# A decoder step with expert retrieval: five tiles by dense product instead of six, in passes of two and three

## The chip, the cores and the metric

The kernel runs on one core of a Trainium2 chip. The metric is the device time of one execution in microseconds; the profile gives the span from the first to the last instruction of one profiled execution. The engines are TensorE (PE in the rows, its weight loads PEld), VectorE (DVE), ScalarE (ACT), GpSimd (POOL) and SyncE (SP), whose queue issues DMAs. All DMAs of the core share 16 DMA engines.

## The reference

One decoder layer over 1024 prompt tokens and 64 sampled ones (8 sequences of 8). A mixer (attention and a recurrence) comes first, then a retrieval of single-neuron experts (PEER), then a gated addition and a last norm. The part that matters here:

```python
def block(xb):                                   # xb: tokens x 1024
    q = (xb @ wq).reshape(blk, PEER_HEADS, PEER_QDIM)
    ...
    expert = e1 * N_KEYS + e2                    # 8 heads x 16 of 16384 experts
    gate = jax.nn.softmax(sc, axis=-1)
    act = gelu(einsum('td,thkd->thk', xb, u_tab[expert]))
    return einsum('thk,thkd->td', gate * act, v_tab[expert])
```

Each token picks 8 x 16 = 128 of 16384 experts. The first table (`u_tab`, 64 MB) gives a dot product per pick, the second (`v_tab`, 64 MB) a row that is added to the token's output with a weight.

## The kernel before

The tokens lie in nine tiles of 128 rows: tiles 1 to 8 are the prompt, tile 0 holds the 64 sampled tokens, two half-sets of 64 slots on 128 partitions. The mixer half of the program ends near 2170 us; it has done the dot products of tiles 0 to 3 already. The expert half, from `expert_half` (line 1782) on, does the rest. Every row of the first table is gathered: GpSimd issues an indirect DMA of 128 rows x 4 KB = 512 KB (`gather`, line 334) into one of 6 row buffers, VectorE multiplies and sums (line 396).

The second table's sum is made in two ways:

- **By gather**, for tiles 7, 8 and 0: 128 + 128 + 64 gathers, each followed on VectorE by `accumulate` (line 2278), which adds weight times row to the tile's rows of h in place.
- **By dense product**, for tiles 1 to 6 (`DENSE`). The weights of a tile are spread into a dense matrix of 128 tokens x 16384 experts: VectorE makes one-hot rows times weight (`weighted`, line 2290), ScalarE one-hot columns (line 2128), TensorE multiplies them (`spread`, line 1997), four tokens in a group and 32 groups in a tile; ScalarE copies the result out, and a 2 MB DMA writes it to memory (four a tile). Then TensorE runs over the whole table: 128 blocks of 128 rows (512 KB each, four buffers, `block_in`, line 1903), for each block two products of 512 columns per tile (`v_block`, line 2012). A product accumulates in a bank of 512 columns, two banks a tile; three tiles fill six of the eight banks, so six tiles take two passes. The spread weights come back in chunks of four blocks (`chunk`, line 1895, three buffers), in runs of 512 bytes. After a pass VectorE adds the banks to the tiles' rows of h (`add_dense`, line 2299), which SyncE's queue loads for it.

The order is written out by hand. VectorE goes through steps of eight gathers: steps 0 to 79 are the dot products of tiles 4 to 8 (16 steps each), steps 80 to 119 the accumulations of tiles 7, 8 and 0 (16, 16 and 8), and `TAIL` = 120 is the end of the gathers. All other work is tied to a step: `W_STEPS` says which groups are spread in which steps (count, first step, end), `V_STEPS` which steps hold the blocks of each pass, `ADD_AT` where a pass is added, `GATES` and `BEGIN` in which order and at which step the nine tiles take their gate (norm, two products, last norm, output). TensorE goes through the same steps but waits for VectorE only where it needs its result, at a group's one-hots and at a gate; in the steps between it can run ahead. SyncE's queue takes everything in one order; a load of a block waits until the buffer's block has been used.

```python
LINE = [(p, j) for p in range(EARLY, len(PARTS)) for j in range(n_slots(p) // STEP)]
TAIL = N_LINE
...
for i in range(GROUP):
    for b in range(2):
        m = t_.matmul(bank[2 * i + b][:, :], wc[:, k % 3, i * P:(i + 1) * P, r],
                      vb[:, n % 4, b * 512:(b + 1) * 512], start=(e == 0), stop=(e == NK - 1))
```

Of the kernel before, what the change touches and what calls it, by code (L numbers as in the profile page):

```python
# [11 lines left out]
P = 128  # L12
D = 1024
KD = D // P
# [4 lines left out]
ALLT = TILES + 1  # L19
# [100 lines left out]
EARLY = 4  # L120
PARTS = [("u", i) for i in range(ALLT)] + [("v", 7), ("v", 8), ("v", 0)]
DENSE = range(1, 7)
GROUP, PIECE, EB = 3, 32, 4
NPIECE = P // PIECE
# [17 lines left out]
TAIL = N_LINE  # L142
# [14 lines left out]

W_STEPS = ((96, 0, 9), (32, 17, 29), (32, 33, 45), (32, 49, 57))
V_STEPS = ((10, 60), (61, 124))

# [112 lines left out]
def layer(nc, sems, a, out, h_rows, spill, relaid):  # L273
    with ExitStack() as ctx:
# [1507 lines left out]
        def expert_half(ctx):  # L1782
# [53 lines left out]

            LATE = KD + 6

# [42 lines left out]
            def _(sp):  # L1881
# [7 lines left out]
                def chunk(n):  # L1889
                    if n % CHUNKS == 0:  # L1890
                        all_spilled(GROUP * (n // CHUNKS + 1))
                    if n >= 3:
                        sp.wait_ge(s["vb_used"], EB * (n - 2))
                    grp, k = divmod(n, CHUNKS)
                    sp.dma_start(wc[:, n % 3, :, :].rearrange("p (n t) r -> p n (t r)", t=PIECE),
                                 spill[grp * GROUP * NPIECE:(grp + 1) * GROUP * NPIECE, :, k * EB * PIECE:(k + 1) * EB * PIECE]
                                 .rearrange("n p t -> p n t")).then_inc(wc_in[n % 3], 16)

                def block_in(n):
# [5 lines left out]
                for t in range(END):  # L1905
                    if t in C_LOAD_AT:
                        c_load(sp, C_LOAD_AT[t])
                    if t == LATE_AT:
                        sp.wait_ge(s["sm_ps"], JOBS["q", ALLT - 1, 3] + 1)
                        sp.wait_ge(s["sm_ps"], JOBS["G", W_GROUPS - 1] + 1)  # L1910
                        all_spilled(len(DENSE))
                        for k in range(KD):
                            sp.dma_start(wg[:, k, :], a["ple_gate"][0, k * P:(k + 1) * P, :]).then_inc(s["late_in"], 16)
                        sp.dma_start(wi, a["ple_in"][0].rearrange("(k p) n -> p k n", p=P)).then_inc(s["late_in"], 16)
                        for i, h in ((7, h7), (8, h8), (0, h0)):
                            sp.dma_start(h, h_rows[row0(i):row0(i) + P, :]).then_inc(s["late_in"], 16)
                        sp.dma_start(g_fin, a["norm_final"].rearrange("(o n) -> o n", o=1).to_broadcast([P, D])).then_inc(s["late_in"], 16)
                        with nc.allow_non_contiguous_dma(reason="a weight per channel onto the partitions"):
                            sp.dma_start(g_ple[:, :], a["norm_ple"][0].rearrange("(k p) -> p k", p=P)).then_inc(s["late_in"], 16)
                    if ADD_AT.get(t) == 0:  # L1920
                        all_spilled(len(DENSE))
                        sp.dma_start(hs[:, 0:GROUP, :], h_rows[0:GROUP * P, :].rearrange("(n p) d -> p n d", p=P)).then_inc(s["hs_in"], 16)
                    if t == BEGIN[0]:
                        sp.wait_ge(s["idx_ready"], idx_no(ALLT - 1, 3))
                        for n in range(2):
                            sp.dma_start(ple_of(n), ple_rows(GATES[n])).then_inc(p_in[n], 16)
                    if t == BEGIN[GROUP]:
                        sp.wait_ge(s["y_ready"], GROUP)
                        sp.dma_start(hs[:, 0:GROUP, :], h_rows[GROUP * P:2 * GROUP * P, :].rearrange("(n p) d -> p n d", p=P)).then_inc(s["hs_in"], 16)
                    for n in gates_in(t, 2):  # L1930
# [31 lines left out]
            def _(pe):  # L1962
# [37 lines left out]
                def v_block(n):  # L2000
# [49 lines left out]
                for t in range(END):  # L2050
# [21 lines left out]
                    if t == FOLD_AT:  # L2072
                        pe.wait_ge(s["acc_done"], 3)
                        for b in range(2):
# [8 lines left out]
            def _(act):  # L2083
# [59 lines left out]
                def gate_rms(n):  # L2143
                    i = GATES[n]
                    r = rows_of(i)
                    if i in DENSE:
                        act.wait_ge(s["vacc_free"], (i - 1) // GROUP + 1)
                    elif i:
                        act.wait_ge(s["acc_done"], i - 6)
                    if n == 0:  # L2150
                        act.wait_ge(s["late_in"], 16 * LATE)
                    if n == LAST:
                        act.wait_ge(s["acc_done"], 3)
                    gst, junk = gst_of(n), junk_of(n)
# [91 lines left out]
            def _(dve):  # L2246
# [47 lines left out]
                def add_dense(grp):  # L2294
                    dve.wait_ge(s["vb_used"], NK * (grp + 1))
                    dve.wait_ge(s["hs_in"], 16 * (grp + 1))
                    for i in range(GROUP):
                        for b in range(2):
# [120 lines left out]
```

## Time and profile before

| what | value |
|---|---|
| median of 3 runs | 4445.88 us (4443.93 to 4446.96) |
| the profiled execution | 4446.16 us |
| its span | 4444.4 us |
| PE busy | 3377.0 us, 76% |
| DVE busy | 3097.2 us, 70% |
| POOL busy | 1810.1 us, 41% |
| ACT busy | 959.0 us, 22% |
| DMA | 1258.25 MB, mean 283 GB/s |

The page gives busy times over the whole span, first with totals, then in forty slices; windows cut them by time instead. A share of the DMA is the time that packets took, summed over the 16 engines, over 16 times the length. A product of 32-bit numbers appears as two records on TensorE, and a dot product as two on VectorE. The chain of waits is followed back from the last instruction; what stands in it is what the end waited for.

### The profile page before, as it was taken

The page shows a single profiled execution, that of the slowest core. Times are in us where ns is not written, and L with a number is a line of the kernel's source. Part 1 is how long each engine was busy: PE and PEld are TensorE (multiplying, and loading weights), DVE is VectorE, ACT ScalarE, POOL GpSimd, SP SyncE. Part 2 cuts the span into 40 slices and gives each one's busy share as a digit, 9 for nine tenths or more (in the row PEclk, how much of TensorE's full clock was granted, in tenths as well). Part 3 has the DMA queues.
Part 4 walks back from the last instruction along what each step waited for, and adds up shares of the span by engine and source line. Part 5 has one row for each costly group of instructions (what it writes and reads, how often), then busy time and mean ns, then how long its engine had stood idle before and what let it go on. Part 6 is the DMA issues. An engine that isn't in the chain of part 4 may idle for free.

```text
span 4444.4 us, 45522 instructions
## 1 busy us (share of the span) xinstructions
PE 3377.0 (76%) x15950; PEld 2728.7 (61%) x15950; DVE 3097.2 (70%) x6931; ACT 959.0 (22%) x2154; POOL 1810.1 (41%) x1503
## 2 busy tenths in 40 slices
PE   3557977686866685656476799899996998869798
PEld 2537977675865575656465477676674656546463
DVE  0234385979698868987598778788696776777751
ACT  0112121121121212021398033233250110000003
POOL 4000003323324543456233555555554665566540
PEclk8668988797887887777666899999998999989899
DMA  9313426676656886678667999999999999999970
GB/s 290 99 58 141 166 110 256 229 263 214 243 212 236 308 299 245 239 284 297 250 247 258 377 361 395 361 386 372 360 374 364 378 396 376 397 393 388 391 293 18
DMA packets 434399, 1258.25 MB, mean 283 GB/s; under 512 B 62039, under 2 KB 179319, under 8 KB 406506
## 3 DMA queue, kind: packets, MB, share of 16 engines
q0 software_dynamic: 209232, 762.41, 46.3%
q1 hardware_dynamic: 210554, 421.53, 26.5%
q10 hardware_dynamic: 14384, 71.40, 4.1%
q8 instruction: 127, 2.08, 0.2%
q14 instruction: 102, 0.84, 0.1%
HBM read 1194.11 MB, written 86.15 MB: 288 GB/s over the span
## 4 chain that ended last, share of the span: by engine, by line
DMA 18%; PE 14%; DVE 8%; ACT 4%; POOL 4%; issue 2%; ACTq 1%; SPq 0%; DVEq 0%; POOLq 0%
DMA expert_rows<-in_peer_u_dram,slot_data 9%; PE pbank L2012 8%; DMA expert_rows<-in_peer_v_dram,slot_data 8%; POOL expert_rows L334 4%; DVE expert_rows L396 3%; PE pbank L2041 3%; ACT late_sb L2128 2%; DMA v_blocks<-in_peer_v_dram 1%; DVE late_sb L2278 1%; ACT late_sb L2130 1%; PE pbank L1980 1%; PE pbank L1997 1%; ACTq L2129 1%; DVE late_sb L2290 1%; PE pbank L2047 1%
## 5 line engine op out<-in xcount | busy, mean ns | idle before, releaser
L334 POOL DMA_INDIRECT expert_rows<-in_peer_u_dram,slot_data x1088 | 1396.1, 1283 | 2227.4 <-DVE slot_data L396 1363.6
L396 DVE CUSTOM_DVE_ANT_0 expert_rows<-expert_rows,c_three 128x1024 f32<-128x1024 f32 x1088 | 1297.3, 1223 | 336.2 <-DMA expert_rows<-in_peer_u_dram,slot_data 322.9
L2012 PE MATMUL pbank<-v_blocks,w_chunks 128*128 128x512 f32 x3072 | 1394.8, 612 | 157.3 <-DMA v_blocks<-in_peer_v_dram 101.2
L2012 PEld LDWEIGHTS pbank<-v_blocks,w_chunks 128*128 128x128 f32 x3072 | 941.4, 310 | 557.6 <-issue 192.2
L2278 DVE SCALAR_TENSOR_TENSOR late_sb<-expert_rows,slot_data,late_sb 128x1024 f32<-128x1024 f32 x320 | 411.2, 1285 | 162.9 <-DMA expert_rows<-in_peer_v_dram,slot_data 156.3
L334 POOL DMA_INDIRECT expert_rows<-in_peer_v_dram,slot_data x320 | 361.8, 1130 | 221.9 <-DVE late_sb L2278 170.5
L1997 PE MATMUL pbank<-late_sb 128*128 128x128 f32 x1536 | 272.9, 338 | 86.7 <-ACT late_sb L2130 56.9
L1997 PEld LDWEIGHTS pbank<-late_sb 128*128 128x128 f32 x1536 | 249.7, 244 | 133.6 <-issue 123.1
L1077 PE MATMUL mbank<-att_sc,att_pT 128*128 128x128 f32 (+1 forms) x672 | 136.7, 388 | 235.9 <-DVE att_sc L1671 212.5
L1077 PEld LDWEIGHTS mbank<-att_sc,att_pT 128*128 128x128 f32 (+1 forms) x672 | 127.0, 292 | 243.0 <-issue 217.3
L2290 DVE TENSOR_SCALAR late_sb<-iota,slot_rows 128x128 f32<-128x128 f32 x768 | 219.5, 373 | 61.0 <-ACT slot_rows L2119 47.8
L2128 ACT ACTIVATE late_sb<-iota,slot_rows 128x128 f32<-128x128 f32 x768 | 243.4, 390 | 10.7 <-ACT weight_stage L2137 4.5
L866 PE MATMUL mbank<-aT_sb,w_ring 128*128 128x128 f32 x1536 | 195.2, 289 | 9.3 <-DMA w_ring<-relaid_weights 9.3
L866 PEld LDWEIGHTS mbank<-aT_sb,w_ring 128*128 128x128 f32 x1536 | 192.9, 207 | 9.7 <-issue 9.7
L958 PE MATMUL mbank<-cT_sb,w_ring 128*128 128x128 f32 x1536 | 183.9, 282 | 10.5 <-DMA w_ring<-relaid_weights 10.5
L1374 ACT ACTIVATE att_pT<-mbank 128x512 f32<-128x512 f32 (+1 forms) x84 | 44.7, 584 | 675.0 <-PE mbank L1077 675.0
L958 PEld LDWEIGHTS mbank<-cT_sb,w_ring 128*128 128x128 f32 x1536 | 181.1, 199 | 11.5 <-DMA w_ring<-relaid_weights 11.5
L1089 PE MATMUL mbank<-att_pT,att_sc 128*128 128x128 f32 (+1 forms) x672 | 136.8, 287 | 8.0 <-ACT att_pT L1374 7.9
L2130 ACT ACTIVATE late_sb<-late_sb,one 128x512 f32<-128x512 f32 x192 | 138.6, 722 | 13.5 <-issue 0.3
L1090 PE MATMUL mbank<-att_sc,att_pT 128*128 128x128 f32 (+1 forms) x672 | 134.7, 284 | 0.0
L1671 DVE TENSOR_TENSOR att_sc<-att_sc,mbank 128x512 f32<-128x512 f32 (+1 forms) x168 | 101.9, 668 | 28.2 <-PE mbank L1090 28.1
L1494 DVE TENSOR_SCALAR cacc_sb<-cin_sb,conv_w_sb 128x128 f32<-128x128 f32 (+1 forms) x108 | 23.6, 281 | 132.1 <-ACT cin_sb L1318 109.3
(404 smaller groups left out, 4225.1 us busy)
## 6 DMA issues: line engine op xcount, KB each, us to landing
w_ring<-relaid_weights SPq DMA_DIRECT2D x168, 1024.0 KB, 6.9
v_blocks<-in_peer_v_dram SPq DMA_DIRECT2D x256, 512.0 KB, 11.4
w_chunks<-spread_weights SPq DMA_DIRECT2D x64, 768.0 KB, 22.2
spread_weights<-weight_stage ACTq DMA_DIRECT2D x12, 2048.0 KB, 10.1
spread_weights<-late_sb ACTq DMA_DIRECT2D x12, 2048.0 KB, 10.8
late_sb<-relaid_weights ACTq DMA_DIRECT2D x20, 1024.0 KB, 9.3
expert_rows<-in_peer_u_dram,slot_data POOLq DMA_INDIRECT x1088, 8.1
w_ring<-in_w_in_dram SPq DMA_DIRECT2D x9, 1024.0 KB, 12.0
```

Source lines behind the costliest of these rows:

```text
L334: nc.gpsimd.indirect_dma_start(rows[:, n % RING, :], None, u_tab if kind == "u" else v_tab, bass.IndirectOffsetOnAxis(ap=idx[:, at:at + 1] ...
L396: nc.vector.tensor_tensor_reduce(out=rows[:, n % RING, :], in0=rows[:, n % RING, :], in1=c[:, i % 3, :], scale=1.0, scalar=0.0, op0=ALU.mu ...
L866: m = t.matmul(bank[6 + b % 2][:, c * P:(c + 1) * P], w[:, k, (n % 2) * P:(n % 2 + 1) * P], aT[:, k, :], start=(k == 0), stop=(k == KD - 1))
L958: m = t.matmul(dst[:, r * P:(r + 1) * P], w[:, k, (r % 2) * P:(r % 2 + 1) * P], cT[:, k, :], start=(k == 0), stop=(k == KD - 1))
L1077: m = t.matmul(bank[hh // 4][0:r, (hh % 4) * P:(hh % 4) * P + r], bt[0:r, hh, 0:r], rhs, start=True, stop=True)
L1089: t.matmul(bank[b][0:r, o:o + r], xx[0:r, hh, 1, 0:r], t1[0:r, hh, 0:r], start=True, stop=True)
L1997: m = t_.matmul(dst[:, q * P:(q + 1) * P], ab[:, g % 4, 1, q, :], ab[:, g % 4, 0, q, :], start=True, stop=True)
L2012: m = t_.matmul(bank[2 * i + b][:, :], wc[:, k % 3, i * P:(i + 1) * P, r], vb[:, n % 4, b * 512:(b + 1) * 512], start=(e == 0), stop=(e == ...
L2128: ac.activation(b[:, q, :], iota[:, :], ACT.Abs, bias=eT[:, 2, at + q:at + q + 1])
L2130: ac.activation(b, b, ACT.Relu, scale=-1.0, bias=one[:, :]).then_inc(s["bt_ready"], 1)
L2278: v.scalar_tensor_tensor(h, rows[:, n % RING, :], dots[:, i, k:k + 1], h, ALU.mult, ALU.add).then_inc(used[n % RING], 1)
L2290: m = v.tensor_scalar(ab[:, g % 4, 0, q, :], iota[:, :], eT[:, 1, at + q:at + q + 1], eT[:, 0, at + q:at + q + 1], ALU.is_equal, ALU.mult)
```

## The change

Tile 6 leaves the dense product and is gathered from the second table like tiles 7, 8 and 0. The first pass takes tiles 1 and 2, the second tiles 3, 4 and 5, each still over all 128 blocks. A chunk of the first pass is 512 KB instead of 768. The gathers of the second table begin with tile 6, whose rows of h take the place of the query buffer (`pq`), so the loads at step 59 wait for the last scores and not the last queries. `TAIL` moves from 120 to 136. The passes take the steps 7 to 44 and 46 to 139, where they took 10 to 59 and 61 to 123; the weights of tiles 1 and 2 are spread before the first pass (64 groups instead of 96) and those of tiles 3, 4 and 5 in it, where it was 4, 5 and 6. The gates of tiles 1, 2, 6, 7, 8 and 0 come during the gathers and those of 3, 4 and 5 at the end.

```diff
-PARTS = [("u", i) for i in range(ALLT)] + [("v", 7), ("v", 8), ("v", 0)]
-DENSE = range(1, 7)
+PARTS = [("u", i) for i in range(ALLT)] + [("v", i) for i in (6, 7, 8, 0)]
+GROUPS = ((1, 2), (3, 4, 5))
+DENSE = range(1, 6)
+BESIDE = (6, 7, 8, 0)
...
-W_STEPS = ((96, 0, 9), (32, 17, 29), (32, 33, 45), (32, 49, 57))
-V_STEPS = ((10, 60), (61, 124))
+W_STEPS = ((64, 0, 6), (32, 7, 16), (32, 17, 25), (32, 33, 41))
+V_STEPS = ((7, 45), (46, 140))
...
-ADD_AT = {60: 0, 124: 1}
+ADD_AT = {45: 0, 140: 1}
...
-GATES = (1, 2, 3, 7, 8, 0, 4, 5, 6)
-BEGIN = (63, 68, 73, 97, 113, TAIL, TAIL + 5, TAIL + 6, TAIL + 7)
+GATES = (1, 2, 6, 7, 8, 0, 3, 4, 5)
+BEGIN = (63, 68, 97, 113, 129, TAIL, TAIL + 5, TAIL + 6, TAIL + 7)
...
-            h_of = [h0] + [hs[:, (i - 1) % GROUP, :] for i in DENSE] + [h7, h8]
+            h_of = {0: h0, 6: pq[:, :, :, :].rearrange("p b r t -> p (b r t)"), 7: h7, 8: h8}
...
-                        all_spilled(GROUP * (n // CHUNKS + 1))
+                        all_spilled(GROUPS[n // CHUNKS][-1])
...
+                    first, tiles = GROUPS[grp][0] - 1, len(GROUPS[grp])
+                    sp.dma_start(wc[:, n % 3, 0:tiles * P, :].rearrange("p (n t) r -> p n (t r)", t=PIECE),
...
-                        sp.wait_ge(s["sm_ps"], JOBS["q", ALLT - 1, 3] + 1)
+                        sp.wait_ge(s["sm_ps"], JOBS["s", ALLT - 1, 3] + 1)
...
-                        for i, h in ((7, h7), (8, h8), (0, h0)):
+                        for i, h in ((6, h_of[6]), (7, h7), (8, h8), (0, h0)):
...
-                    if t == BEGIN[GROUP]:
-                        sp.wait_ge(s["y_ready"], GROUP)
+                    if t == BEGIN[len(GROUPS[0])]:
+                        sp.wait_ge(s["y_ready"], len(GROUPS[0]))
+                        h_dense(1)
...
-                    for i in range(GROUP):
+                    for i in range(len(GROUPS[grp])):
                         for b in range(2):
                             m = t_.matmul(bank[2 * i + b][:, :], wc[:, k % 3, i * P:(i + 1) * P, r],
```

How the order moves, at three places. TensorE at the start of the expert half, before (lines 1987 to 1997 spread the weights of a tile, 2012 is the dense product, 374 to 1980 the keys and queries of a tile):

```order
L1987 MATMUL pbank<-ident,slot_data 128x128
L1989 MATMUL pbank<-ident,expert_keys 128x128 x2
L1997 MATMUL pbank<-late_sb 128x128 x128
L1987 MATMUL pbank<-ident,slot_data 128x128
L1989 MATMUL pbank<-ident,expert_keys 128x128 x2
L1997 MATMUL pbank<-late_sb 128x128 x128
L1987 MATMUL pbank<-ident,slot_data 128x128
L1989 MATMUL pbank<-ident,expert_keys 128x128 x2
L1997 MATMUL pbank<-late_sb 128x128 x128
L2012 MATMUL pbank<-v_blocks,w_chunks 128x512 x90
```

TensorE at the same place after the change (1997 to 2007 are the spreading now, 2022 the dense product):

```order
L2007 MATMUL pbank<-late_sb 128x128 x128
L1997 MATMUL pbank<-ident,slot_data 128x128
L1999 MATMUL pbank<-ident,expert_keys 128x128 x2
L2007 MATMUL pbank<-late_sb 128x128 x128
L1997 MATMUL pbank<-ident,slot_data 128x128
L1999 MATMUL pbank<-ident,expert_keys 128x128 x2
L2007 MATMUL pbank<-late_sb 128x128 x4
L2022 MATMUL pbank<-v_blocks,w_chunks 128x512 x4
L2007 MATMUL pbank<-late_sb 128x128 x4
L2022 MATMUL pbank<-v_blocks,w_chunks 128x512 x4
```

The third tile's spreading has moved behind the first block, in turns of one group and one block, and a block has four products instead of six.

GpSimd's last gathers, after the change (336 is the gather; the first row of it is in the mixer half):

```order
L835 DMA relaid_weights<-in_w_out_dram 128x4x256
L336 DMA expert_rows<-in_peer_u_dram,slot_data 128x1024 x448
L2382 UNCONDITIONAL_BRANCH
L1965 UNCONDITIONAL_BRANCH
L336 DMA expert_rows<-in_peer_u_dram,slot_data 128x1024 x640
L336 DMA expert_rows<-in_peer_v_dram,slot_data 128x1024 x448
```

Before, the last of these rows has x320; the others have the same counts.

TensorE from the last gate before the end of the gathers on, before (2075 is the fold of tile 0, 2026 to 2047 a gate):

```order
L2047 MATMUL pbank<-late_sb,key_scores_left 128x512 x4
L2012 MATMUL pbank<-v_blocks,w_chunks 128x512 x60
L2075 MATMUL pbank<-late_sb,p_fold 64x512 x2
L2012 MATMUL pbank<-v_blocks,w_chunks 128x512 x12
L2026 MATMUL pbank<-ident,late_sb 128x64 x8
L2031 MATMUL pbank<-ident,key_scores 128x64 x2
L2012 MATMUL pbank<-v_blocks,w_chunks 128x512 x12
L2041 MATMUL pbank<-late_sb,cT_sb 64x512 x16
L2047 MATMUL pbank<-late_sb,key_scores 64x512 x4
L2012 MATMUL pbank<-v_blocks,w_chunks 128x512 x18
```

And after the change:

```order
L2057 MATMUL pbank<-late_sb,key_scores_left 128x512 x4
L2022 MATMUL pbank<-v_blocks,w_chunks 128x512 x36
L2085 MATMUL pbank<-late_sb,p_fold 64x512 x2
L2022 MATMUL pbank<-v_blocks,w_chunks 128x512 x12
L2036 MATMUL pbank<-ident,late_sb 128x64 x8
L2041 MATMUL pbank<-ident,key_scores 128x64 x2
L2022 MATMUL pbank<-v_blocks,w_chunks 128x512 x6
L2051 MATMUL pbank<-late_sb,cT_sb 64x512 x16
L2057 MATMUL pbank<-late_sb,key_scores 64x512 x4
L2022 MATMUL pbank<-v_blocks,w_chunks 128x512 x12
```

Behind the fold stand 30 products, five blocks of six, where 42 stood, seven blocks.

## Rows read from the trace of the kernel before

**Rows 1.** The page's forty slices of 111 us: DMA busy tenths, then GB/s.
```profile
DMA  9313426676656886678667999999999999999970
GB/s 290 99 58 141 166 110 256 229 263 214 243 212 236 308 299 245 239 284 297 250 247 258 377 361 395 361 386 372 360 374 364 378 396 376 397 393 388 391 293 18
```

**Rows 2.** Windows: length, busy PE, PEld, DVE, ACT, POOL; clock, DMA share, GB/s.
```profile
2178.00:2440.00 262.00, 174.70 (x774) 152.57 (x774) 236.02 (x715) 232.68 (x583) 80.85 (x77) 0.62 0.74 266
...
2600.00:2700.00 100.00, 97.27 (x413) 76.80 (x413) 88.83 (x246) 36.76 (x89) 51.92 (x45) 1.00 1.03 400
...
2440.00:3435.00 995.00, 880.64 (x3206) 670.32 (x3207) 774.93 (x1963) 273.73 (x636) 524.12 (x416) 0.94 0.99 373
...
3140.00:3230.00 90.00, 81.22 (x333) 64.05 (x332) 64.48 (x151) 29.01 (x66) 52.63 (x40) 0.94 0.93 351
...
3435.00:4302.00 867.00, 751.68 (x1689) 489.42 (x1688) 624.73 (x680) 57.21 (x112) 542.02 (x465) 0.93 1.02 387
...
4302.00:4444.00 142.00, 122.84 (x298) 63.10 (x296) 23.84 (x31) 38.48 (x84) 0.00 (x0) 0.93 0.09 30
```

**Rows 3.** DMA queues and issues, 3700 to 3900 us: packets, MB, share of 16 engines.
```profile
q0 software_dynamic: 15598, 56.80, 72.2%
...
q1 hardware_dynamic: 16835, 22.48, 31.4%
...
v_blocks<-in_peer_v_dram SPq DMA_DIRECT2D x32, 512.0 KB, 15.2
...
w_chunks<-spread_weights SPq DMA_DIRECT2D x8, 768.0 KB, 27.4
```

**Rows 4.** Windows of the accumulation's line 2278: length, busy DVE, clock, DMA share, GB/s.
```profile
3970.00:3980.00 10.00, 8.26 (x7) 0.63 1.04 394
4010.00:4020.00 10.00, 8.97 (x8) 1.00 0.94 351
3700.00:3900.00 200.00, 128.30 (x100) 0.95 1.04 397
```

**Rows 5.** The chain of waits: start, length, what.
```profile
2859.89 9.04 PE pbank L1980 x64
...
3354.21 41.34 PE pbank L2012 x96
...
3415.32 11.43 DMA weight_stage<-h_after_mixer
...
3889.91 9.04 DMA expert_rows<-in_peer_v_dram,slot_data
```

**Rows 6.** TensorE's tile and timeline: start, length, instructions [idle before <-releaser].
```profile
L1997 PE MATMUL pbank<-late_sb x1536: 272/275/553, 2191.5 to 3339.7; 128*128 128x128 f32 x192
...
2434.25 2.04 PE L1997 MATMUL pbank<-late_sb 128*128 128x128 f32 x8 [0.39 <-ACT late_sb L2130]
...
2457.27 13.04 PE L2012 MATMUL pbank<-v_blocks,w_chunks 128*128 128x512 f32 x26 [20.98 <-issue]
...
3774.84 22.47 PE L2012 MATMUL pbank<-v_blocks,w_chunks 128*128 128x512 f32 x48 [4.93 <-DMA v_blocks<-in_peer_v_dram]
...
3801.59 22.66 PE L2012 MATMUL pbank<-v_blocks,w_chunks 128*128 128x512 f32 x48 [4.28 <-DMA v_blocks<-in_peer_v_dram]
```

**Rows 7.** Windows of the dot product's line 396 alone: length, busy DVE (records).
```profile
2178.00:2440.00 262.00, 94.57 (x157) 0.62 0.74 266
```

**Rows 8.** Groups of instructions (busy, mean ns), and a window of line 1997.
```profile
L2012 PE MATMUL pbank<-v_blocks,w_chunks 128*128 128x512 f32 x3072 | 1394.8, 612 | 157.3 <-DMA v_blocks<-in_peer_v_dram 101.2
...
L2278 DVE SCALAR_TENSOR_TENSOR late_sb<-expert_rows,slot_data,late_sb 128x1024 f32<-128x1024 f32 x320 | 411.2, 1285 | 162.9 <-DMA expert_rows<-in_peer_v_dram,slot_data 156.3
...
L2290 DVE TENSOR_SCALAR late_sb<-iota,slot_rows 128x128 f32<-128x128 f32 x768 | 219.5, 373 | 61.0 <-ACT slot_rows L2119 47.8
...
2440.00:3395.00 955.00, 99.15 (x768) 97.97 (x768) 0.96 0.99 373
```

**Rows 9.** GB/s in forty slices of 2.5 us, 2600 to 2700 us.
```profile
GB/s 388 416 405 377 378 389 393 402 405 408 411 426 426 398 411 402 464 427 369 386 355 393 406 414 405 398 393 344 378 404 410 413 408 423 426 400 406 408 341 387
```

More of the change, by code:

```diff
@@ L1808, in expert_half @@
             hs = stage_flat.rearrange("p (n d) -> p n d", d=D)
-            h_of = [h0] + [hs[:, (i - 1) % GROUP, :] for i in DENSE] + [h7, h8]
+            h_of = {0: h0, 6: pq[:, :, :, :].rearrange("p b r t -> p (b r t)"), 7: h7, 8: h8}
+            for tiles in GROUPS:
+                for n, i in enumerate(tiles):
+                    h_of[i] = hs[:, n, :]
             after_choice = (sco2[:, :, :].rearrange("p r t -> p (r t)"), sco[:, 0, :, :].rearrange("p r t -> p (r t)"))
@@ L1835, in pp_of @@
                 return rows[:, 5, :] if n == LAST + 1 else pp
-            LATE = KD + 6
+            LATE = KD + 7
             names = ("gate_exp gelu_done w_ready a_ready bt_ready vb_used vacc_free hs_in late_in acc_done "
@@ L1894, in chunk, with h_dense @@
                     grp, k = divmod(n, CHUNKS)
-                    sp.dma_start(wc[:, n % 3, :, :].rearrange("p (n t) r -> p n (t r)", t=PIECE),
-                                 spill[grp * GROUP * NPIECE:(grp + 1) * GROUP * NPIECE, :, k * EB * PIECE:(k + 1) * EB * PIECE]
+                    first, tiles = GROUPS[grp][0] - 1, len(GROUPS[grp])
+                    sp.dma_start(wc[:, n % 3, 0:tiles * P, :].rearrange("p (n t) r -> p n (t r)", t=PIECE),
+                                 spill[first * NPIECE:(first + tiles) * NPIECE, :, k * EB * PIECE:(k + 1) * EB * PIECE]
                                  .rearrange("n p t -> p n t")).then_inc(wc_in[n % 3], 16)
+                def h_dense(grp):
+                    first, tiles = GROUPS[grp][0] - 1, len(GROUPS[grp])
+                    sp.dma_start(hs[:, 0:tiles, :], h_rows[first * P:(first + tiles) * P, :].rearrange("(n p) d -> p n d", p=P)).then_inc(s["hs_in"], 16)
                 def block_in(n):
@@ L1921, in _ @@
                         all_spilled(len(DENSE))
-                        sp.dma_start(hs[:, 0:GROUP, :], h_rows[0:GROUP * P, :].rearrange("(n p) d -> p n d", p=P)).then_inc(s["hs_in"], 16)
+                        h_dense(0)
                     if t == BEGIN[0]:
@@ L2072, in _ @@
                     if t == FOLD_AT:
-                        pe.wait_ge(s["acc_done"], 3)
+                        pe.wait_ge(s["acc_done"], len(BESIDE))
                         for b in range(2):
@@ L2146, in gate_rms @@
                     if i in DENSE:
-                        act.wait_ge(s["vacc_free"], (i - 1) // GROUP + 1)
+                        act.wait_ge(s["vacc_free"], 1 if i in GROUPS[0] else 2)
                     elif i:
-                        act.wait_ge(s["acc_done"], i - 6)
+                        act.wait_ge(s["acc_done"], BESIDE.index(i) + 1)
                     if n == 0:
@@ L2152, in gate_rms @@
                     if n == LAST:
-                        act.wait_ge(s["acc_done"], 3)
+                        act.wait_ge(s["acc_done"], len(BESIDE))
                     gst, junk = gst_of(n), junk_of(n)
@@ L2296, in add_dense @@
                     dve.wait_ge(s["hs_in"], 16 * (grp + 1))
-                    for i in range(GROUP):
+                    for i in range(len(GROUPS[grp])):
                         for b in range(2):
```

1 line of the change is left out of this document (removed).

## The prediction

> **What bounds the kernel now.** I read the forty slices first, then the stretches after the mixer, then the DMA queues inside one of them, and last the chain of waits. The slices [rows 1] show two halves. Up to slice 21 the DMA line goes up and down; from slice 22 to 38 the DMA line stands at 9 without a break and the rate at 345 to 400 GB/s. Cut by what the program does [rows 2], the second half is: A, 2178 to 2440 us, the spreading of tiles 1 to 3 (ScalarE busy 233 of 262 us, DMA share 0.74); B1, 2440 to 3435, the first pass over the second table (share 0.99); B2, 3435 to 4302, the second pass (1.02); C, 4302 to 4444, the tail with the DMA idle (0.09). The share can pass 1, because packets overlap; the most a long stretch shows is 1.04 at 397 GB/s, between 3700 and 3900 [rows 3, 4]. So B is within 4% of the fullest the trace has, and what decides its length is **the DMA work in it**. The chain of waits agrees for B2: step after step is a gather of about 9 us [rows 5]. In B1 it runs over TensorE as well, at the end most of all: 41.34 us of dense product, then 11.43 us for the rows of h that the addition waits for.
>
> **DMA prices.** Between 3700 and 3900 [rows 3] queue 0, which carries gathers alone, held 72.2% of the 16 engines for 200 us, 144.4 us, and moved 56.80 MB, which is 108.3 gathers of 512 KB: **1.333 us of all 16 engines per gather**. Queue 1 held 31.4%, 62.8 us, for 32 table blocks and 8 weight chunks. A block has the gather's bytes in the same runs of 4 KB, so I give it 1.28 (a little less than the gather, which carries small packets too); the chunks then cost (62.8 - 41) / 8 = 2.73 us for 768 KB, so 0.91 us for each tile's third.
> The chunk is dear for its bytes: 0.79 MB in 2.73 us is 288 GB/s, against 0.524 MB in 1.333 us, 393 GB/s, for the gather. Its runs are 512 B long. The Trainium skill (DMA: Bandwidth & Descriptors, Specifications) states that 512 B is enough for line rate. By that rule a chunk's third, 0.26 MB, would cost 0.67 us, the 32 thirds that go would give back 21 us and not 29, and the sum below would come out 8 us higher; the rows price it, and I take them.
>
> **The change, part by part.**
> *Stretch A gets shorter.* The spreading of 96 groups runs from 2191.5 to 2436.3 us [rows 6], 2.55 us a group. Now 64 groups come before the first dense product, at the same density (64 in six steps, 96 in nine): 163 us instead of 245, **-82 us**. The first block follows the last group after 21 us, as before [rows 6]. But gathers ran in A too: 157 / 2 = 78 dot products (each is two records) [rows 7], at 0.3 a us; the 82 us that go take 25 gathers along, which then stand in B.
> *Stretch B gets more DMA work.* Tile 6's 128 gathers and those 25: 153 x 1.333 = 204 us. The 32 chunks of pass one lose a third: -32 x 0.91 = -29 us. Writes of spread weights in B: 12 before (tiles 4 to 6), 12 now (tiles 3 to 5), 0; the four that disappear lay in A, beside a DMA that was not full. The h rows of tile 6 only move from one load to another: 0. Sum **+175 us** of DMA work. B held 1862 us at a mean share of (0.99 x 995 + 1.02 x 867) / 1862 = 1.004, that is 1869 us of work, so at that share **+174 us**.
> *Stretch C.* Behind the fold stand 7 table blocks before and 5 now, as the order shows. At 12 records of 454 ns (1394.8 us / 3072 [rows 8]) a block is 5.4 us: **-11 us**. Tile 0's gate work and three dense tiles at the end are the same.
> Sum: -82 + 174 - 11 = **+81 us**.
> *What costs or gives nothing.* TensorE loses 512 records of dense product, 512 x 454 ns = 232 us, and a sixth of the spreading; VectorE gains 128 accumulations of 1.285 us and loses 128 of the 768 one-hot instructions (a sixth of 219.5 us) [rows 8], +128 us; GpSimd issues 128 gathers more, at 1.2 us (542 / 465). All of this lies beside the DMA. In B2 VectorE is busy 625 of 867 us and GpSimd 542, with 465 issues [rows 2]; a gather takes 867 / 465 = 1.86 us there, and VectorE's share of it is 1.285. If the DMA cover went away, VectorE would be next, at about 1.35 us a gather. The load of the last weights (step 59) now falls into pass two instead of pass one: the same bytes in the same full stretch, 21 steps ahead of the first accumulation, which waits for it. SyncE reaches it only when TensorE is nearly through with step 58, by which time the scores it waits for are done; the blocks queued behind it have up to four buffers ahead of them. The wait of the second h load is for two outputs instead of three, long past.
> *What I cannot read off.* The share of B may move both ways. Upwards: in B1 TensorE was busy 881 of 995 us and 97% in one 100 us window [rows 2]; with 8 records per block instead of 12 it stops holding up the blocks. If all of B ran at the 1.04 between 3700 and 3900, it would last (1869 + 175) / 1.04 = 1965 us, that is 103 and not 174 us longer, and the total would be +10. Downwards: pass two now spreads 128 blocks over 94 steps where it had 63, TensorE runs ahead to the next gate and then idles, and gathers run alone. Four blocks take 26.8 us beside the gathers [rows 6], so 123 blocks take some 820 us and six gates some 100, and about 310 us of B2 are left to gathers alone. Two short windows with hardly a block show 1.04 and 0.94 [rows 4]. At 0.94 to 0.99, 10 to 25 us are lost; with all of B2 at 0.94 it lasts 1259 / 0.94 = 1339 us and not the 1234 it would at 1.02, +105 (1259 is its DMA work now: 720 gathers, 123 blocks, 31 chunks, and 57 us for some 22 MB of other loads at the gather's rate). I take the two as cancelling, since B1's gain, 770 us at 0.99 to 1.03, is about 30 us.
> Prediction: the profiled execution took 4446.16 us (span 4444.4), 0.3 us above the median of 4445.88; +80 gives **4526 us**.
>
> **Rivals.**
> *TensorE paces, and the DMA follows (faster).* For it: B1's chain, and 97% busy. Then pass one would take its TensorE work: 128 blocks x 3.6 us, 99 us of spreading for three tiles [rows 8], eight queries of 9 us [rows 5] and their scores, about 640 us, and in pass two gathers would go at VectorE's 1.35 to 1.4 us: 720 x 1.4 = 1008 us. End: 2178 + 180 + 640 + 30 between the passes + 1008 + 131 = about 4170 us. Against it: pass two would move 466 MB in 1008 us, 462 GB/s, and no stretch of [rows 2] shows over 400. It decides only from the point where the DMA can carry that. Chance 0.05.
> *The DMA has more to give than 400 GB/s (faster).* Single slices of 2.5 us show 426 and 464 GB/s [rows 9]. If the fewer chunks let B run at 426 throughout, its bytes, 707 MB now (995 us at 373, 867 at 387) plus 153 x 0.524 - 8.4 = 779 MB, take 1829 us: -33 - 82 - 11, or 4320 us. Against it: the same row falls to 341, and no slice of [rows 1] exceeds 400. Chance 0.04. The Trainium skill (HBM Reference, Specifications) gives about 358 GB/s as a core's share and about 425 for a core that streams alone; the trace contradicts the first as a limit, with 397 over 200 us, and does not reach the second; by the second the time would be close to this rival's.
> *B runs full throughout (about no change).* All of B at 1.04 as worked out: +10, 4456 us. For it: 3700 to 3900 did that. Against it: dips such as 0.93 between 3140 and 3230 [rows 2], which stay. Chance 0.12, half of it inside 0.2%.
> *Gathers alone cannot fill the DMA (slower still).* Six row buffers with a gather of 9 us, an issue of 1.2 and an accumulation of 1.3 turn over in 11.5 us, 1.9 us a gather; if that latency does not fall when blocks become rarer, pass two takes 720 x 1.9 = 1368 us and not 1234: about 4660 us. Against it: the windows with hardly a block hold 7 and 8 accumulations in 10 us [rows 4]. Chance 0.10.
> The forecast, 4490 to 4570: 0.69. That the change does less than it says is excluded by the order: 448 gathers from the second table where 320 stood.
>
> **Numbers.** Range 4458 to 4595: from B at its fullest to B2 half way to the last rival; the two faster rivals and the worst of the last lie outside. Measurement tells 0.2%, about 9 us, from no change. Faster 0.09, same 0.06, slower 0.85.
>
> **What would show it.** Right: dense products begin near 2375 us instead of 2457, pass one ends near 3140, the last accumulation near 4395; GB/s in B stays between 370 and 400 while the total rises by 50 MB to about 1308; TensorE's busy time falls by about 280 us without the end moving forward. Wrong: gathers in pass two at 1.5 us or less each, a rate above 410 GB/s over 100 us, or DMA shares well under 0.95 in pass two.

## The result and the profile after

The changed kernel takes **4559.1 us** (median of 4 runs, 4548.9 to 4568.5) beside 4445.0 us for the kernel before on the same chip: 114 us more, ratio 1.0256 [1.0227, 1.0284]. The forecast (4490 to 4570) and the range hold; the number, 4526, is 33 us low. The profiled execution of after took 4568.47 us, with a span of 4566.7, so the trace has 42 us to explain. Lines of the kernel have moved: 334 is 336 now, 396 is 398, 1997 is 2007, 2012 is 2022, 2278 is 2288, 2290 is 2300, 2299 is 2309.

The page after, engines and slices, to be read beside [rows 1]:

```profile
PE 3141.1 (69%) x15179; PEld 2533.8 (55%) x15179; DVE 3228.9 (71%) x6929; ACT 882.8 (19%) x1960; POOL 1957.8 (43%) x1631
...
DMA  9323436666666976775789999999999999999980
GB/s 297 81 97 115 157 139 239 245 235 244 244 236 232 342 281 238 257 274 215 286 286 395 366 396 390 356 402 334 362 340 370 388 397 371 368 388 377 381 320 19
DMA packets 435880, 1308.48 MB, mean 287 GB/s; under 512 B 64039, under 2 KB 164935, under 8 KB 408506
```

TensorE lost 236 us and VectorE gained 132, while the end moved back. The full half begins a slice earlier (a slice is 114 us here and 111 before), and it holds slices of 334 and 340 GB/s, where the lowest of the kernel before is 360.

The stages of after, as in [rows 2] (length, busy PE, PEld, DVE, ACT, POOL, clock, DMA share, GB/s): A, B1, B2, C.

```profile
2178.00:2357.00 179.00, 117.35 (x518) 103.13 (x518) 160.17 (x482) 155.56 (x391) 56.24 (x53) 0.62 0.74 268
2357.00:3145.00 788.00, 641.61 (x2390) 480.17 (x2390) 614.83 (x1598) 259.49 (x607) 399.97 (x315) 0.91 1.00 380
3145.00:4436.00 1291.00, 820.45 (x2022) 539.50 (x2022) 991.78 (x1275) 69.05 (x130) 835.11 (x714) 0.81 0.99 371
4436.00:4566.00 130.00, 110.22 (x264) 53.71 (x264) 23.26 (x31) 38.44 (x84) 0.00 (x0) 0.89 0.06 20
```

B moves 788 x 0.380 + 1291 x 0.371 = 778 MB; 779 were predicted. It does so at 374 GB/s; 779 MB in the predicted 2036 us would have been 383. So the bytes are right and **the rate is what missed**. All of the miss lies in B: from the first dense product to the last accumulation it is 2062 us (2374.2 to 4436.6), 216 more than before, where 174 were forecast. Cut anew, by which table is gathered beside the blocks; before:

```profile
2440.00:3717.00 1277.00, 1146.52 (x3828) 842.80 (x3829) 978.91 (x2308) 309.06 (x705) 710.80 (x566) 0.95 0.99 374
3718.00:4303.00 585.00, 485.81 (x1067) 316.79 (x1066) 421.53 (x334) 21.88 (x43) 354.61 (x314) 0.91 1.03 391
```

And after, the same two stretches, the worst 60 us of the second pass, and two windows of 100 us next to each other:

```profile
2357.00:3673.00 1316.00, 1004.87 (x3412) 729.28 (x3413) 1015.76 (x2404) 296.40 (x673) 728.96 (x587) 0.88 0.99 372
3674.00:4437.00 763.00, 456.54 (x1001) 290.34 (x1000) 591.31 (x468) 32.15 (x64) 505.38 (x442) 0.79 1.00 378
...
3380.00:3440.00 60.00, 1.94 (x5) 0.93 (x3) 53.50 (x124) 4.21 (x6) 43.59 (x33) 0.55 0.85 293
3800.00:3900.00 100.00, 0.00 (x0) 0.00 (x0) 85.31 (x67) 2.73 (x4) 76.91 (x66) 0.51 0.96 360
3700.00:3800.00 100.00, 85.93 (x182) 55.56 (x180) 69.34 (x54) 0.00 (x0) 57.76 (x55) 0.91 1.04 396
```

The first-table part nearly keeps its rate. The stretch of second-table gathers, called **the v stretch** from here, falls from 391 to 378. The last two rows say how: with blocks between the gathers the DMA moves 396 GB/s; where TensorE waits at a gate (PE 0.00), gathers run all but alone, 66 in 100 us, and leave it at 360.

### The profile page after: what moved, and what is told of

The parts are those of the page before. It is cut to its first block, busy times and chain, and to the rows that moved or that the text cites. A ratio compares the mean times of both kernels' runs of the same rounds, so it can differ in the third digit from the quotient of the medians.

```text
span 4566.7 us, 43966 instructions
## 1 busy us (share of the span) xinstructions
PE 3141.1 (69%) x15179; PEld 2533.8 (55%) x15179; DVE 3228.9 (71%) x6929; ACT 882.8 (19%) x1960; POOL 1957.8 (43%) x1631
## 2 busy tenths in 40 slices
DMA packets 435880, 1308.48 MB, mean 287 GB/s; under 512 B 64039, under 2 KB 164935, under 8 KB 408506
## 3 DMA queue, kind: packets, MB, share of 16 engines
q8 instruction: 120, 1.97, 0.2%
## 4 chain that ended last, share of the span: by engine, by line
DMA 20%; DVE 11%; POOL 8%; PE 6%; issue 3%; ACT 2%; DVEq 1%; ACTq 1%; POOLq 0%
DMA expert_rows<-in_peer_u_dram,slot_data 12%; DMA expert_rows<-in_peer_v_dram,slot_data 8%; POOL expert_rows L336 8%; DVE expert_rows L398 4%; PE pbank L2022 3%; DVE late_sb L2288 1%; PE pbank L2051 1%; ACT late_sb L2138 1%; PE pbank L2007 1%; DVE late_sb L2300 1%; ACT late_sb L2140 1%; ACTq L2139 0%; PE pbank L1990 0%; DVE sums L456 0%; DVE sums L452 0%
## 5 line engine op out<-in xcount | busy, mean ns | idle before, releaser
L2022 PE MATMUL pbank<-v_blocks,w_chunks 128*128 128x512 f32 x2560 | 1197.5, 625 | 184.2 <-DMA v_blocks<-in_peer_v_dram 150.4
L2022 PEld LDWEIGHTS pbank<-v_blocks,w_chunks 128*128 128x128 f32 x2560 | 783.8, 311 | 541.7 <-issue 232.7
L336 POOL DMA_INDIRECT expert_rows<-in_peer_v_dram,slot_data x448 | 511.0, 1141 | 256.2 <-DVE late_sb L2288 108.0
L2007 PE MATMUL pbank<-late_sb 128*128 128x128 f32 x1280 | 223.0, 333 | 114.5 <-DVE late_sb L2300 48.1
L2007 PEld LDWEIGHTS pbank<-late_sb 128*128 128x128 f32 x1280 | 205.1, 240 | 160.7 <-issue 151.9
L2036 PE MATMUL pbank<-ident,late_sb 128*128 128x128 f32 (+1 forms) x64 | 13.6, 382 | 319.2 <-DVE late_sb L2324 319.0
L2300 DVE TENSOR_SCALAR late_sb<-iota,slot_rows 128x128 f32<-128x128 f32 x640 | 183.7, 373 | 41.7 <-ACT slot_rows L2129 34.6
L2138 ACT ACTIVATE late_sb<-iota,slot_rows 128x128 f32<-128x128 f32 x640 | 202.8, 390 | 6.8 <-ACT weight_stage L2147 3.3
L2288 DVE SCALAR_TENSOR_TENSOR pqT_sb<-expert_rows,slot_data,pqT_sb 128x1024 f32<-128x1024 f32 x128 | 164.5, 1285 | 53.2 <-DMA expert_rows<-in_peer_v_dram,slot_data 48.0
L2036 PEld LDWEIGHTS pbank<-ident,late_sb 128*128 128x128 f32 (+1 forms) x64 | 10.9, 203 | 324.7 <-issue 324.2
```

Of the source, the lines that this page charges most:

```text
L336: nc.gpsimd.indirect_dma_start(rows[:, n % RING, :], None, u_tab if kind == "u" else v_tab, bass.IndirectOffsetOnAxis(ap=idx[:, at:at + 1] ...
L2007: m = t_.matmul(dst[:, q * P:(q + 1) * P], ab[:, g % 4, 1, q, :], ab[:, g % 4, 0, q, :], start=True, stop=True)
L2138: ac.activation(b[:, q, :], iota[:, :], ACT.Abs, bias=eT[:, 2, at + q:at + q + 1])
L2288: v.scalar_tensor_tensor(h, rows[:, n % RING, :], dots[:, i, k:k + 1], h, ALU.mult, ALU.add).then_inc(used[n % RING], 1)
L2300: m = v.tensor_scalar(ab[:, g % 4, 0, q, :], iota[:, :], eT[:, 1, at + q:at + q + 1], eT[:, 0, at + q:at + q + 1], ALU.is_equal, ALU.mult)
```

## The experiments

For each the v stretch is given from the first accumulation's start to the last one's end: 585 us for 320 gathers before (1.83 us each), 763 for 448 after (1.70). The explanation that the first runs set against the prediction's was that the stretches without blocks, as stretches, cost the time, and that mixing would win it back. The intervals of two ratios together leave a difference between two changed kernels open by some 15 to 20 us either way (an estimate from their widths), so gains of 20 to 35 us below are clear of noise but not exact. The trace of after is 9 us longer than its median, so a difference between two traces can be a little larger than that between medians.

**e1: blocks spread more evenly over the second pass.** SyncE loads a step's blocks only when VectorE has used the first row of the step before.

```diff
+                        if grp == 1 and t < TAIL:
+                            part, j = LINE[t - 1]
+                            row = FIRST[part] + j * STEP
+                            sp.wait_ge(used[row % RING], row // RING + 1)
```

> The blocks of pass two are loaded only when VectorE has taken the first row of the step before, so that they no longer come in bursts with long gaps. Theory A (pass two lost time because gathers ran alone for some 360 us, at 1.45 to 1.5 us each instead of 1.28): TensorE's long waits at the gates shrink, the DMA share of pass two rises from 0.99 to 1.02 or more, and the time falls by 30 to 60 us against the changed kernel, to about 4500 to 4530. Rival B (the DMA work alone decides and I priced a gather too low; in what order the bytes come is all one): within 10 us of the changed kernel's 4559. Rival C (TensorE paces): slower, since TensorE now waits more often.

Measured: 4560.8 us, ratio 1.0255 [1.0213, 1.0297], no change that can be told from zero. The v stretch of e1:

```profile
3668.00:4432.00 764.00, 506.79 (x1050) 306.18 (x1048) 591.03 (x468) 32.14 (x64) 512.13 (x442) 0.82 1.01 382
```

764 us, as long as after's, though the mix is more even: TensorE's longest wait at a gate in this stretch falls from 118 us to 28. Bursts and pauses are not themselves the cost; in these two orders the gathers and blocks take the same time. Why the even mix stands at 382 GB/s, and not at the 397 of the fullest windows, was not tried.

**e2: the first pass stretched over 15 more steps**, so that the second has 79 steps for its blocks instead of 94.

```diff
-V_STEPS = ((7, 45), (46, 140))
+V_STEPS = ((7, 60), (61, 140))
...
-ADD_AT = {45: 0, 140: 1}
+ADD_AT = {60: 0, 140: 1}
```

> The boundary between the passes moves from step 45 to step 60, where it was before the change; the gathers and everything else stay. Theory A: pass two has 128 blocks over 79 steps instead of 94, gathers run alone for about 150 us instead of 360, and the time falls by 15 to 35 us, to about 4525 to 4545. Rival B: 4559 within 10 us. Rival C: pass one, with 1 block in 5 us, loses nothing, pass two gets denser: slower.

Measured: 4575.6 us, 1.0295 [1.0264, 1.0326], 16 us above after, which is within the noise of the two, and not the 15 to 35 us less that mixing was to give. The v stretch of e2:

```profile
3662.00:4452.00 790.00, 546.79 (x1196) 350.85 (x1196) 591.49 (x468) 32.15 (x64) 510.75 (x444) 0.84 1.01 381
```

More blocks fall into it (1045 product records / 12 = 87, after some 850 / 12 = 71), and it takes 790 us. The four stretches so far lie within 6 us of one line, 1.50 us per gather plus 1.30 per block: before 320 x 1.50 + 80 x 1.30 = 584, after 672 + 92 = 764, e1 with 75 blocks 770, e2 785. The two numbers were fitted to before and after, so it says only that a gather has its own price of about 1.5, above the 1.333 of the prediction.

**e3, e4: half the columns of the dense product**, in the kernel after (e3) and before (e4); the addition takes the same half.

```diff
-                        for b in range(2):
+                        for b in range(1):
...
```

> The changed kernel with only the first 512 columns of each dense product (the other half of the second table's sum for tiles 1 to 5 is left out); all DMAs stay. Theory A and rival B: TensorE's work is beside the DMA, and the time changes by less than 20 us (A: if anything up, since blocks are used up faster and gathers run alone for longer). Rival C: half of 1197 us of dense product goes, and the time falls by 100 us or more.

> The same cut in the kernel before (half the columns of the dense product of tiles 1 to 6 left out, all DMAs kept). Theory A and B: pass one loses the little that TensorE cost there, 0 to 30 us, pass two nothing: 4415 to 4445. Rival C (TensorE paced pass one before the change): half of 696 us of dense product goes from pass one, and the time falls by 100 us or more.

Measured: e3 4556.0 us (1.0254 [1.0214, 1.0294]), 3 less than after, which cannot be told from zero; e4 4403.0 (0.9917 [0.9887, 0.9947]), 42 less than before by the medians, 37 by the ratio. e3, first pass and v stretch:

```profile
2357.00:3135.00 778.00, 464.68 (x1880) 336.04 (x1881) 616.18 (x1603) 260.99 (x614) 400.58 (x318) 0.79 1.01 387
3678.00:4443.00 765.00, 285.04 (x577) 160.12 (x576) 591.31 (x468) 32.23 (x65) 498.38 (x443) 0.67 1.00 377
```

e4, first-table part, v stretch, tail:

```profile
2440.00:3692.00 1252.00, 792.01 (x2823) 549.59 (x2823) 975.05 (x2303) 307.64 (x705) 703.24 (x563) 0.81 1.01 380
3692.00:4278.00 586.00, 300.35 (x582) 168.71 (x583) 422.00 (x334) 22.03 (x44) 331.31 (x315) 0.74 1.03 391
4278.00:4399.00 121.00, 103.42 (x251) 48.41 (x250) 21.00 (x27) 38.45 (x84) 0.00 (x0) 0.92 0.11 38
```

TensorE's work cost the kernel before 25 us in the first-table part (1277 to 1252) and 20 in the tail; in after it costs 10 in the first pass, which are gone again before the v stretch (it starts at 3678 us, in after at 3674), and 14 in the tail (from 130 us to 116). In neither v stretch does it count: 765 and 586 us with TensorE at 37 and 51%.

**e5: half of each accumulation** for tiles 6, 7 and 8.

```diff
+                    if i in (6, 7, 8):
+                        h = h[:, 0:512]
+                        v.scalar_tensor_tensor(h, rows[:, n % RING, 0:512], ...
```

> The changed kernel, in which VectorE accumulates only the first 512 columns of each gathered row for tiles 6, 7 and 8 (half of their second-table sum is left out); the gathers are whole. Read on the stretch of accumulations (448 gathers in 764 us in the changed kernel, 1.705 us each) and on the window in which gathers run alone (1.49 us each). If VectorE paces gathers that run alone: about 1.37 us or less there. If the turn of the six row buffers paces (issue, transfer, accumulation, divided by six): 0.64 / 6 = 0.11 us less per gather everywhere, 384 x 0.11 = 41 us off the time. If GpSimd's issue paces alone and the DMA paces beside blocks: no change within 10 us.

Measured: 4530.3 us, 1.0190 [1.0163, 1.0218], 29 less than after. The v stretch of e5 up to tile 0, and the window that stood at 360 GB/s:

```profile
3664.00:4292.00 628.00, 390.95 (x853) 251.01 (x851) 297.94 (x397) 21.85 (x43) 368.08 (x384) 0.81 1.03 398
3800.00:3900.00 100.00, 4.43 (x13) 3.05 (x14) 57.09 (x77) 5.17 (x13) 70.60 (x73) 0.50 1.01 397
```

Gathers, still all but alone, now come 73 in 100 us and fill the DMA. With shorter accumulations the stretch up to tile 0 stands at 398.

**e6: nine row buffers** for the second table; the three more are the tokens' rows `c`, free by then. Nothing is left out.

```diff
+WIDE = RING + 3
...
+            return rows[:, k, :] if k < RING else c[:, k - RING, :]
```

> The changed kernel with nine row buffers instead of six for the gathers of the second table (the three buffers of c are free by then). If six buffers are too few to keep the DMA full: the 448 gathers fall from 1.705 us towards 1.58 us, which is the DMA work at a share of 1.04, and the time falls by 40 to 60 us. If the DMA (beside blocks) and GpSimd's issue (alone) pace: within 10 us of 4559.

Measured: 4536.6 us, 1.0206 [1.0182, 1.0229], 22.5 less than after, between what the two expectations had (40 to 60, and under 10). The v stretch, and a window without blocks:

```profile
3670.00:4406.00 736.00, 458.40 (x1008) 292.42 (x1007) 591.36 (x468) 32.18 (x64) 494.06 (x444) 0.81 1.02 393
3850.00:3900.00 50.00, 0.00 (x0) 0.00 (x0) 46.55 (x37) 2.73 (x4) 38.71 (x36) 0.50 0.98 369
```

37 accumulations in 50 us, 1.35 us each, and VectorE busy 93%: the number that the prediction had named for VectorE as the next bound. GpSimd is as full in this window: 36 issues of 38.71 us in all and 11.6 us between them, with no wait for a buffer. So the two are not told apart here.

**e7: 29 later chunk loads of the second pass left out**; the products work on old chunks.

```diff
+                    if n >= CHUNKS + 3:
+                        return
...
```

> The changed kernel without the 29 later chunk loads of pass two (TensorE multiplies with old weights, so the sums of tiles 3 to 5 are wrong there); blocks and gathers stay. By my prices (a chunk of 768 KB is 2.73 us of DMA): -79 us in all, of which -48 us in the stretch of accumulations (71 blocks, 0.68 us each). Theory D (fitted to the two stretches of accumulations, 1.825 us a gather at 0.25 block each before and 1.705 us at 0.16 now: a gather costs 1.50 us of time wherever it stands, a block with its quarter of a chunk 1.30 us more and not 1.92, since it uses capacity that gathers leave): the chunk's share is small, -0 to -25 us in all.

Measured: 4501.8 us, 1.0126 [1.0099, 1.0154], 57 less than after, so both expectations missed. It is 1.97 us for a chunk (1.4 to 2.6 with the noise), where the prediction had 2.73. That is 0.786 MB at 399 GB/s, about as much per byte as anything else. The Trainium skill (DMA: Bandwidth & Descriptors, Specifications) says that 512 B is enough for line rate. This run agrees with it, with 1.97 us, and the prediction's reading of the queue's share against it was wrong.

**e8: tile 6 gathers nothing**; its 128 gathers and accumulations are left out, and the steps close up.

```diff
-PARTS = [("u", i) for i in range(ALLT)] + [("v", i) for i in (6, 7, 8, 0)]
+PARTS = [("u", i) for i in range(ALLT)] + [("v", i) for i in (7, 8, 0)]
...
```

> The changed kernel without tile 6's 128 gathers and accumulations (its second-table sum is left out); pass two then has 78 steps instead of 94, its gate comes at step 73. By my prices: 128 x 1.333 = 171 us less, about 4388. Theory D: 128 x 1.50 = 192 us less, about 4367. If bursts and stretches alone mattered for themselves (theory A, which the paced run speaks against): over 205 us less, under 4355.

Measured: 4370.9 us, 0.9832 [0.9805, 0.9858], 188 less than after: **1.47 us for a gather in its place**. At 1.333 the 128 would have been 171, which lies at the very edge of the noise (188 less or more 17), so this run alone only just speaks against it.

**e9, e10: the two edits together in after, and nine buffers in the kernel before.**

> The changed kernel with both edits that shortened it one by one: nine row buffers for the gathers of the second table, and 512 of 1024 columns accumulated for tiles 6, 7 and 8 (half of that sum is left out). Alone they gave 22.5 us (4536.6) and 29 us (4530.3). Theory fill (after the edits the DMA engines are simply full: 397 to 398 GB/s in nearly every 50 us of the stretch of second-table gathers, so that there is one and the same lack of fill, some 30 us, which either edit takes away): the two together give little more than the better one, 4520 to 4532, with the stretch of second-table gathers at 720 to 735 us. Rival, two causes (VectorE's length and the turn of the buffers each cost their own part): the gains add, 4500 to 4515, with the stretch at 700 to 712 us.

> The kernel before with nine row buffers for the second-table gathers, nothing left out. Theory fill: blocks cover the gathers nearly everywhere there, 585 us of the stretch at 391 GB/s against 397 at best, so at most 585 x 6 / 397 = 9 us are to be had: 4434 to 4446, a ratio of 0.9975 to 1.000. Rival (the turn of six buffers limits every gather, with blocks beside it or not): the same share of the stretch as in the changed kernel, 585 x 28 / 763 = 21 us or more, 4415 to 4425.

Measured: e9 4524.2 us (1.0176 [1.0157, 1.0196]); e10 4441.1 us, 0.9994 [0.9981, 1.0008]. e9, v stretch and the window without blocks, and the v stretch of e10 below them:

```profile
3668.00:4391.00 723.00, 449.73 (x984) 285.35 (x984) 386.04 (x468) 32.17 (x64) 438.11 (x443) 0.80 1.02 397
3800.00:3900.00 100.00, 6.49 (x16) 3.97 (x17) 59.66 (x81) 5.18 (x13) 72.78 (x77) 0.50 1.03 409
```

```profile
3729.00:4301.00 572.00, 478.75 (x1035) 306.59 (x1035) 421.57 (x334) 21.86 (x43) 350.69 (x317) 0.90 1.03 396
```

The gains of 29 and 22.5 come to 35 together and not to 51. By the times alone that lies within the noise, but the v stretch says the same (28 us shorter in e5, 27 in e6, 40 in e9), and at 397 GB/s it has no more to give: both edits take away the same lack of fill. In the kernel before the same buffers shorten the v stretch from 585 to 572 us in the trace, whose v stretch starts 11 us later, and the median by nothing that can be told from zero: there the blocks all but filled it already. No version that does the whole work beats the kernel before for certain.

**e11, e12: no loads of blocks and chunks in the second pass after the first few**, with six and with nine buffers; gathers have the DMA to themselves.

```diff
+                    if n >= NK + 4:
+                        return
...
```

> The changed kernel without the loads of weight blocks and chunks in pass two after the first few (the dense product there works on old data): the gathers of pass two have the DMA engines to themselves. Theory fill: with six row buffers a second-table gather alone takes 1.45 to 1.52 us at 345 to 362 GB/s, as in the stretches without blocks of the changed kernel, so 448 take 650 to 680 us. Rival (a gather costs its own DMA time, 1.33 to 1.37, wherever it stands, and what is missing in those stretches is a start-up or an end of the blocks): 595 to 615 us for the 448 at 385 GB/s or more.

> The same without the loads, and with nine row buffers for the second-table gathers. Theory fill: the wait for a free buffer goes, and the next bound is VectorE's accumulation with its gap (37 in 50 us, 1.35 us each, in the stretch without blocks of the run with nine buffers) or the issue on GpSimd (1.07 + 0.30 = 1.37 us): 448 take 605 to 620 us, 40 to 65 less than with six. Rival (three more buffers do nothing for gathers alone, they only let the loads of blocks and the gathers mix better): within 10 us of the run with six.

Measured: e11 4419.9 us (0.9942 [0.9919, 0.9965]), e12 4399.7 (0.9893 [0.9871, 0.9914]). The v stretch of e11, and of e12 below it:

```profile
3614.00:4285.00 671.00, 414.22 (x968) 279.86 (x966) 590.58 (x468) 32.19 (x65) 515.85 (x444) 0.81 0.96 352
```

```profile
3619.00:4261.00 642.00, 420.26 (x981) 284.06 (x981) 590.92 (x468) 32.17 (x64) 488.52 (x445) 0.83 0.97 368
```

Alone and with six buffers a gather takes 671 / 448 = **1.50 us**: the fitted price, measured by itself. With nine it is 1.43; the fall of 29 us is less than the 40 to 65 expected. What paces e11, by the waits of GpSimd in its v stretch (us in total, times, longest):

```profile
POOL expert_rows L336 <- issue: 133.7, 428, 1.0
POOL expert_rows L336 <- DVE late_sb L2293: 13.1, 12, 2.0
POOL expert_rows L336 <- DVE pqT_sb L2293: 3.2, 4, 1.0
```

GpSimd issues for 515.85 us, has some 0.30 us between two issues (133.7 in all) and waits for a free buffer only 16 us: 666 of 671. So here the issue itself is the pace, 1.16 + 0.30 us. The prediction had the issue at 1.2 us and called it covered; with the gap it is dearer than the DMA's 1.333. The window of after that stood at 360 GB/s, 3800 to 3900, shows the same:

```profile
POOL expert_rows L336 <- issue: 19.9, 63, 1.0
POOL expert_rows L336 <- DVE pqT_sb L2288: 4.9, 3, 1.6
```

With the 76.91 us of its issues that is all of the 100 us. In e12 GpSimd's issues and gaps are 627 of 642 us (488.52 + 138.4), but VectorE is full as well: it is busy 590.92 us and waits for rows only 10 us.

```profile
DVE pqT_sb L2315 <- DMA expert_rows<-in_peer_v_dram,slot_data: 7.6, 6, 4.1
DVE pqT_sb L2315 <- DMA c_three<-in_peer_v_dram,slot_data: 2.8, 5, 1.5
```

## Why the prediction was right, and 33 us short

- **Stretch A, -82 us: right.** The first product starts at 2374.2 us, predicted 2375, and 110 dot records (55 gathers) stand in it for 157.
- **Bytes of B and chunks: right in sum.** 1308.48 MB. But a chunk was priced at 2.73 us and measured 1.97 (e7). With a third of that, 0.66, the first pass gives back 21 us and not 29. The 72 MB more were so priced at 174 us; at 397 GB/s they are 181.
- **End of the first pass: right**, 3140 predicted. The addition's first row in the timeline (instructions: shortest, median, longest ns; first and last start):

```profile
L2309 DVE TENSOR_TENSOR weight_stage<-weight_stage,pbank x4: 681/682/687, 3142.7 to 3144.5; 128x512 f32<-128x512 f32 x4
```

- **Gather price, 1.333 us: too low; this is the step that failed.** It was read in the fullest window of before [rows 3], as queue 0's share of the DMA's time, where a block stood ready for every moment in which no gather ran. Such a price is what a gather takes from the DMA, not what it takes of time once blocks are rarer. Alone one costs 1.50 (e11), in its place 1.47 (e8, with the noise 1.34 to 1.60). On tile 6's gathers alone that is 17 to 21 us.
- **"I take the two as cancelling": failed, by the same cause.** The loss in the second pass was put at 10 to 25 us and the gain in the first at 30. The loss came: in after the lack of fill, against the 397 GB/s of the fullest 200 us before [rows 4], is 763 x (397 - 378) / 397 = 37 us of the v stretch, and 35 came off the total when it was taken away (e9); in the kernel before the same reading gives 9, and 4 came off with nine buffers (e10, within its interval of nothing). The same edit, nine buffers, takes 22.5 us in one and 4 in the other. So of the trace's 42 us some 28 are this. By the same reading the first-table part makes some 9 (from 74 us of lack to 83) and the price of the bytes 7; that sum is read from rows, not tested. e9 lands within 2 us of the predicted number, in part by luck: its v stretch is fuller, at 397 GB/s, than the 391 of the kernel before, and that makes up for part of the other two.
- **The gain in the first pass came, and was lost at the head of the second.** Against 397 GB/s the first pass lacked 995 x (397 - 373) / 397 = 60 us before [rows 2] and lacks 788 x (397 - 380) / 397 = 34 in after, a gain of 26 where some 30 were forecast. TensorE did hold the kernel before back (e4) and does so less now (e3). But the first-table gathers that fall into the second pass, before and after:

```profile
3435.00:3717.00 282.00, 265.88 (x623) 172.48 (x622) 203.98 (x346) 35.33 (x69) 186.69 (x151) 0.96 1.00 377
```

```profile
3145.00:3673.00 528.00, 363.26 (x1022) 249.11 (x1023) 400.93 (x807) 36.91 (x66) 328.98 (x272) 0.84 0.97 361
```

  lacked 14 us and lack 48 now, so the first-table part as a whole stands at 372 beside 374. This is read from rows, not tested. The worst of it is the window of 3380 to 3440 above at 293 GB/s, 60 x (397 - 293) / 397 = 16 us. There TensorE stands at the gate of its first tile and SyncE at the load behind it (waits, and the timeline with [idle before]):

```profile
SPq L1936 <- DVE slot_data L467: 63.7, 1, 63.7
```

```profile
3446.36 1.94 PE L2036 MATMUL pbank<-ident,late_sb 128*128 128x128 f32 x8 [64.42 <-DVE late_sb L2324]
```

  SyncE's wait was 12.8 us before. The prediction said of the later steps in this queue that the blocks behind have four buffers ahead of them; here 64 us pass without a block being loaded, while VectorE, with dot products and the last key search, is busy 53.5 of 60.
- **Tail, -11 us: right.** But the last accumulation, forecast near 4395, ended at 4436.6, all of it B's doing. From the last accumulation's end to the end of the span: 4566.7 - 4436.6 = 130, before 141.
- **TensorE, -280 us: right in direction, too much in size.** It lost 236. Its products were fewer as said but 1197.5 us / 2560 = 468 ns apiece, not 454; little time hung on it (e3).
- **Rivals.** That gathers alone cannot fill the DMA is true in kind, but the rival's 1.9 us a gather and 4660 us were too much. Alone it is 1.50 (e11). A gather lands 6.2 us after its issue there (median) and not 9, so the latency does fall when blocks become rarer, as the prediction had held against this rival, and six buffers are hardly waited for. That the DMA has more to give is not what happened, nor did TensorE pace; B full throughout (4456) fell with the v stretch.

## What to carry to other kernels

In this kernel a price worked out from a queue's busy share held only while other transfers filled every gap. Before adding to one stream and thinning the other, price the stream by what it does alone: its issue with the gap behind it, the turn of its buffers, its consumer. Here DMA (1.333), VectorE (1.35) and issue (1.2 + 0.3) lay within 13% of one another, so no one of them was a safe bound.

## What the runs showed of the hardware

- Gathers of 512 KB alone reach 409 GB/s over 100 us with a share of 1.03 (e9), above the 400 of the kernel before with blocks between them [rows 2], once nine buffers and short accumulations let them.
- The issue of a gather on GpSimd took longer in runs with a busier VectorE. Issues on GpSimd in e5's v stretch up to tile 0, and in e12's (ns: shortest, median, longest):

```profile
L336 POOL DMA_INDIRECT expert_rows<-in_peer_v_dram,slot_data x384: 932/936/1858, 3663.2 to 4291.2; - x192
```

```profile
L358 POOL DMA_INDIRECT expert_rows<-in_peer_v_dram,slot_data x297: 937/1072/1948, 3618.7 to 4247.8; - x149
```

  0.94 us with VectorE at 47%, 1.07 with VectorE at 92%, and single ones near 2. These two runs differ in buffers and blocks as well, and the medians of before (0.94 at 72%) and after (1.07 at 78%) lie as far apart. The Trainium skill (SBUF — State Buffer, SBUF: two separate sides) describes a pair of ports that VectorE, with two inputs in SBUF against a GpSimd instruction that reads SBUF, and GpSimd take from each other for a whole instruction. The trace shows 0.14 us more in the median, not a whole accumulation of 1.285; whether these ports are behind it, and why some issues take twice as long, was not tried.
- Why nine buffers shorten the mean issue as well (515.85 / 444 = 1.16 us in e11, 488.52 / 445 = 1.10 in e12) stays open.
